# Another order of the work between in-projection and attention in a two-layer hybrid backbone

## What was changed

On TensorE the retention scores of two heads come first behind the last panel, then those of the other two, the key transposes, the products of decayed keys and values, the context scores, and the gMLP product, which runs while VectorE makes the states. VectorE takes its work in the matching order and norms the gate's input one panel earlier; the square root moves with it. ScalarE makes the high parts of key and queries at once and those of the first output weight panel behind the retention copies. GpSimd splits the queries once the key products are there and the first output weight panel after them. The decayed queries lie in the two weight slots of that panel, and the weighted scores are laid out anew, so that the buffers do not collide.

```diff
--- before.py
+++ after.py
@@ -108,15 +108,17 @@
         xT = sb("xT", [P, KC, NT])
-        St, _, qfb, _, _, kfb, _ = overlay([
-            ("St", [P, 5, 2, 2, HD], F32), ("zh01", [P, 256], F32), ("qfb", [P, 2, 2, NT], F32), ("zh67", [P, 2, NT], F32),
+        St, _, _, _, _, kfb, _ = overlay([
+            ("St", [P, 5, 2, 2, HD], F32), ("zh01", [P, 256], F32), ("zh25", [P, 4, NT], F32), ("zh67", [P, 2, NT], F32),
             ("zl01", [P, 2, NT], F32), ("kfb", [P, 6, 2, 256], F32), ("zl67", [P, 2, NT], F32)])
...
         zl = sb("zl", [P, KC, NT], F32R)
-        _, _, _, oc, _, _, _, gsq, _ = overlay([
-            ("raw_o", [P, 2, 2048], F32), ("wh0_o", [P, 2048], F32), ("wh1_o", [P, NT], F32), ("oc", [P, NT], F32),
-            ("wh1_p", [P, 512], F32), ("wl0_o", [P, 2048], F32), ("wl1_o", [P, NT], F32), ("gsq", [P, NT], F32),
+        _, qf_f, _, _, oc, _, qf_b, _, _, gsq, _ = overlay([
+            ("raw_o", [P, 2, 2048], F32), ("qf_f", [P, 2, NT], F32), ("wh0_o", [P, 512], F32), ("wh1_o", [P, NT], F32), ("oc", [P, NT], F32),
+            ("wh1_p", [P, 512], F32), ("qf_b", [P, 2, NT], F32), ("wl0_o", [P, 512], F32), ("wl1_o", [P, NT], F32), ("gsq", [P, NT], F32),
             ("wl1_p", [P, 512], F32)])
+        qfb = (qf_f, qf_b)
         raw = [sb(f"raw{i}", [P, 2048]) for i in range(2)]
@@ -170,15 +172,18 @@
                                 ("cu", [P, 2, NT], F32)]
-        mixers = mix_base + [("cvt", [P, 6, 256], F32), ("vT", [P, 3, NT], F32), ("rtmp", [P, 2, SX], F32),
-                             ("shuf", [P, SX], F32), ("cmst", [P, 2, 24], F32), ("raw_n", [P, 2048], F32)]
-        vtok, rg, aq, ak, rq, rk, cu, cvt, vT, rtmp, shuf, cmst, raw_n = overlay(mixers)
+        mixers = mix_base + [("cvt", [P, 6, 256], F32), ("vT", [P, 3, NT], F32), ("shuf", [P, SX], F32), ("rtmp", [P, 2, SX], F32),
+                             ("raw_n", [P, 2048], F32), ("cmst", [P, 2, 24], F32)]
+        vtok, rg, aq, ak, rq, rk, cu, cvt, vT, shuf, rtmp, raw_n, cmst = overlay(mixers)
...
         cmsq = vT[:, 0:2, :].rearrange("p a (t n) -> p (a t) n", n=256)
-        _, Pm, _, osb = overlay([
-            ("pad_p", [P, NT], F32), ("Pm", [P, 4, NT], F32), ("gn", [P, 2, NT], F32), ("osb", [P, 2, NT], F32)],
+        _, pm_x, _, _, osb = overlay([
+            ("cvt_r", [P, 6, 256], F32), ("pm_x", [P, 4, SX], F32), ("vT_p", [P, 256], F32), ("tmp_p", [P, 3, SX], F32),
+            ("osb", [P, 2, NT], F32)],
             under=[(n + "_r", s, d) for n, s, d in mix_base])
+        pm_c, = overlay([("pm_c", [P, 4, SC], F32)], under=[(n + "_c", s, d) for n, s, d in mix_base[:5]])
@@ -572,12 +577,12 @@
             lo_a(1, 1, slot=1)
-            with pool.Fori(2, NP_IN + 1) as a:
+            with pool.Fori(2, NP_IN) as a:
                 lo_a(a, 0)
...
                 if l:
-                    for a in range(A_IN[l] + 1, A_OUT[l] + 1):
+                    for a in range(A_IN[l] + 1, A_OUT[l]):
                         lo_a(a, 0, slot=int(a == A_IN[l] + 1))
@@ -589,18 +594,20 @@
                     for r in range(2):
-                        nc.gpsimd.tensor_tensor(qfb[:, d, r, 0:P * nq].rearrange("p (c n) -> p c n", n=P),
+                        nc.gpsimd.tensor_tensor(qfb[d][:, r, 0:P * nq].rearrange("p (c n) -> p c n", n=P),
                                                 rq[:, r, 0:P * nq].rearrange("p (c n) -> p c n", n=P),
...
                                                 ).then_inc(sem("qf_rdy"), 1)
-                pool.wait_ge(sem("qf_rdy"), 4 * l + 4)
-                pool.wait_ge(sem("loA"), 2 * A_OUT[l] + 2)
                 pool.wait_ge(sem(f"qk_hi{l}"), 1)
                 lo(akl, ak[:, :], akh, f"qk_lo{l}")
+                pool.wait_ge(sem("u_mm"), 3 * l + 3)
                 for q in range(4):
...
                     lo(aql[:, q, 0:W], aq[:, q, 0:W], aqh[:, q, 0:W], f"qk_lo{l}")
+                lo_a(A_OUT[l], 0)
+                lo_a(A_OUT[l], 1)
                 for n in range(ATT_AT[l], ATT_AT[l + 1]):
@@ -855,9 +862,9 @@
                         act.wait_ge(sem("use_a"), 2 * (a0 + p) + h + 1)
-                        if p == 0:
+                        if p == 0 or p + 1 == NP_IN:
                             pass
-                        elif l == 0 and p + 1 < NP_IN:
+                        elif l == 0:
                             hi_a(a0 + p + 1, h, "ld_in0", ld[p + 2])
@@ -889,7 +896,7 @@
                             nc.scalar.activation(tab[:, :, :], tab[:, :, :], ACT.Exp).then_inc(sem("tab_exp"), 1)
-                        if p == NP_IN - 1 and h == 0:
+                        if p == NP_IN - 2 and h == 1:
@@ -903,30 +910,33 @@
                     act.wait_ge(sem("ret_o"), 4 * l + 2 * s + r + 1)
-                    c0, n, bank = (0, SX, 0) if s == 0 else (SX, SC, 5)
+                    c0, n = (0, SX) if s == 0 else (SX, SC)
+                    bank = 5 if s or l else 0
                     copy(osb[0:64, r, c0:c0 + n], ps[0:64, bank + r, 0:n])
-                    last = copy(osb[64:128, r, c0:c0 + n], ps[64:128, bank + 1 - r, 0:n])
-                    if s or l:
-                        last.then_inc(sem(f"osb_rdy{l}"), 1)
-                cm_hi(0)
-                cm_hi(1)
+                    copy(osb[64:128, r, c0:c0 + n], ps[64:128, bank + 1 - r, 0:n]).then_inc(sem(f"osb_rdy{l}"), 1)
...
                 copy(akh, ak[:, :]).then_inc(sem(f"qk_hi{l}"), 1)
+                for q in range(4):
+                    copy(aqh[:, q, 0:W], aq[:, q, 0:W]).then_inc(sem(f"qk_hi{l}"), 1)
+                cm_hi(0)
+                cm_hi(1)
+                if l == 0:
+                    cm_hi(2)
                 copy_out(0, 0)
+                if l == 0:
+                    cm_hi(3)
                 copy_out(1, 0)
                 if l == 0:
-                    cm_hi(2)
-                    cm_hi(3)
                     copy_out(0, 1)
...
-                for q in range(4):
-                    copy(aqh[:, q, 0:W], aq[:, q, 0:W]).then_inc(sem(f"qk_hi{l}"), 1)
+                for h in range(2):
+                    hi_a(A_OUT[l], h, *PANEL_AT[A_OUT[l]][1:])
                 gn_jobs = [(r, c0, c1) for r in range(2) for c0, c1, s in parts(l == 0)]
@@ -1445,6 +1455,8 @@
                     for h in range(2):
+                        if p == NP_IN - 2 and h == 0:
+                            gate_norm(0)
                         if name in ("rk", "rq", "aq0", "aq1") or (name == "akav" and h == 0):
@@ -1462,8 +1474,10 @@
                             mod_add(J_IN + p - 1)
-                        if p > CV_AT:
-                            gate_norm(2 * (p - CV_AT - 1) + h)
+                        if p == NP_IN - 2 and h == 0:
+                            gate_norm(1)
+                        if p == NP_IN - 1 and h == 0:
+                            gate_norm(3)
                     if l == 0:
@@ -1508,8 +1522,8 @@
                     n = (SX, SC)[s]
-                    src = ps[:, (5, 6, 3, 4)[h], :] if s == 0 else ps[:, (7, 2)[h % 2], SC * (h // 2):SC * (h // 2) + SC]
-                    dst = Pm[:, h, 0:SX] if s == 0 else Pm[:, h, SX:NT]
+                    src = ps[:, (5, 6, 3, 4)[h], :] if s == 0 else ps[:, 5 + h % 2, SC * (h // 2):SC * (h // 2) + SC]
+                    dst = (pm_x, pm_c)[s][:, h, :]
                     V.scalar_tensor_tensor(dst.rearrange("p (c q) -> p c q", q=P), src.rearrange("p (c q) -> p c q", q=P), SCALE,
@@ -1536,23 +1550,25 @@
                 dve.wait_ge(sem("tab_rdy"), l + 1)
+                weigh(0, 0)
+                weigh(1, 0)
                 for c2 in range(3):
                     decayed_keys(c2)
-                weigh(0, 0)
-                weigh(1, 0)
+                weigh(2, 0)
+                weigh(3, 0)
+                states()
+                if l == 0:
+                    for h in range(4):
+                        weigh(h, 1)
                 dve.wait_ge(sem("cm_mm"), l + 1)
...
                 gate(1)
-                states()
-                weigh(2, 0)
-                weigh(3, 0)
                 gate_lo(0)
+                if l == 0:
+                    gate(2)
                 gate_lo(1)
                 if l == 0:
-                    gate(2)
                     gate(3)
-                    for h in range(4):
-                        weigh(h, 1)
                     gate_lo(2)
@@ -1900,45 +1916,42 @@
-                pe.wait_ge(sem("cm_vn"), l + 1)
+                def ret_scores(r, s):
+                    for i in range((4, 2)[s]):
+                        c = 4 * s + i
+                        for q in range(2):
+                            b, h = 64 * q, 2 * r + q
+                            at = P * i if s == 0 else SC * r + P * i
+                            last = MM(ps[:, (5, 6, 3, 4)[h] if s == 0 else 5 + q, at:at + P], rk[b:b + 64, r, P * c:P * c + P],
+                                      rq[b:b + 64, r, P * c:P * c + P], start=True, stop=True)
+                    last.then_inc(sem("ret_sc"), 2)
```

(55 more changed lines are left out.)

## The program it belongs to

```python
rq, rk, rv, rg, aq, ak, av, cu, cv = split_in(zx @ w_in[l])
ret_x, _, _ = retention_mixer(rq, rk, rv, rg, ret_decay_f[l], ret_decay_b[l], ret_norm_g[l], st_f, st_b, rope)
att_x = window_attention(q, k, av..., ck, cvv, attn_sink[l])
cm_x = chunk_gating(cu, cv, cm_norm_g[l], cm_w_s[l], cm_b_s[l])
x = x + mx[2] * (jnp.concatenate([ret_x, att_x, cm_x], axis=-1) @ w_out[l])
x = x + mx[5] * swiglu(modulate(rms_norm(x, norm2_g[l]), mx[3], mx[4]), w_gate[l], w_up[l], w_down[l])
...
# retention, per chunk of 128 and direction (forward and backward are added):
sc = einsum('bhqd,bhkd->bhqk', qi, ki) * intra
o = einsum('bhqk,bhkv->bhqv', sc, vi) + einsum('bhqd,bhdv->bhqv', qi * q_decay, s)
s = s * chunk_decay + einsum('bhkd,bhkv->bhdv', ki * k_decay, vi)
...
# gMLP gate, per chunk of 128 and group of 64 channels:
s = einsum('gpq,bcqgd->bcpgd', w_s, vn) + b_s.T[:, :, None]
return u * s
```

## Baseline

| what | value |
|---|---|
| median of 3 runs | 1833.65 us (1830.45 to 1837.69) |
| the profiled execution: its own time | 1832.44 us |
| the profiled execution: its span | 1830.5 us |
| TensorE matmul busy | 1632.7 us (89%) |
| VectorE busy | 827.1 us (45%) |
| ScalarE busy | 592.4 us (32%) |
| GpSimd busy | 614.8 us (34%) |
| chain that ended last, by engine | PE 74%, DVE 13%, ACT 5%, issue 5%, POOL 1% |

### Its profile

One profiled execution on the slowest core, in us unless ns is written; L12 is line 12 of the kernel. 1 busy time (PEld: TensorE's weight loads), 2 busy tenths in 40 slices (PEclk: granted clock), 3 DMA queues, 4 the chain that ended last, 5 costly groups with the idle time before them and its releaser, 6 DMA issues.

```text
span 1830.5 us, 25693 instructions
## 1 busy us (share of the span) xinstructions
PE 1632.7 (89%) x10030; PEld 1355.0 (74%) x10030; DVE 827.1 (45%) x1335; ACT 592.4 (32%) x1013; POOL 614.8 (34%) x331
## 2 busy tenths in 40 slices
PE   4799984778989999999999998996689789999997
PEld 2588763447777888888888887875357688988986
DVE  3642244662432232332223245435554667577675
ACT  4222124652253111111111116332652543443433
POOL 0822231002214232323232221233103287676771
PEclk8799987889989999999999998998889899999998
DMA  6554530000314322133333210131001333232221
GB/s 232 179 191 141 158 93 1 1 1 24 105 56 161 115 93 91 50 111 115 115 100 106 69 47 24 47 92 47 1 1 25 113 96 111 70 115 92 91 70 46
DMA packets 122197, 155.27 MB, mean 85 GB/s; under 512 B 20352, under 2 KB 89872, under 8 KB 122128
## 3 DMA queue, kind: packets, MB, share of 16 engines
q1 hardware_dynamic: 122128, 154.32, 26.3%
HBM read 152.21 MB, written 2.10 MB: 84 GB/s over the span
## 4 chain that ended last, share of the span: by engine, by line
PE 74%; DVE 13%; ACT 5%; issue 5%; SPq 2%; DMA 1%; POOL 1%; DVEq 0%; ACTq 0%; POOLq 0%
PE ps L1830 12%; PE ps L1831 12%; PE ps L1832 12%; PE ps L2140 3%; PE ps L2141 3%; PE ps L2142 3%; PE ps L2237 2%; PE ps L2239 2%; PE ps L2238 2%; PE ps L1755 2%; PE ps L2026 2%; PE ps L2252 2%; PE ps L2048 2%; PE ps L2254 2%; PE ps L2253 2%
## 5 line engine op out<-in xcount | busy, mean ns | idle before, releaser
L519 POOL TENSOR_TENSOR wl<-raw,wh 128x1024 fp32r<-128x1024 f32 (+1 forms) x182 | 364.3, 2010 | 741.9 <-ACT wh L641 741.7
L1830 PE MATMUL ps<-zh,wh 128*128 128x512 f32 x1248 | 434.8, 348 | 9.0 <-POOL zl L519 5.7
L1831 PE MATMUL ps<-zl,wh 128*128 128x512 f32 x1248 | 431.9, 346 | 0.0
L1832 PE MATMUL ps<-zh,wl 128*128 128x512 f32 x1248 | 428.3, 343 | 0.0
L1830 PEld LDWEIGHTS ps<-zh,wh 128*128 128x128 f32 x1248 | 236.1, 189 | 68.4 <-issue 28.9
L641 ACT ACTIVATE wh<-raw 128x1024 fp32r<-128x1024 f32 (+1 forms) x182 | 155.2, 868 | 331.0 <-PE ps L1832 240.0
L1832 PEld LDWEIGHTS ps<-zh,wl 128*128 128x128 f32 x1248 | 235.1, 188 | 30.8
L1831 PEld LDWEIGHTS ps<-zl,wh 128*128 128x128 f32 x1248 | 235.8, 189 | 28.1
L1688 DVE TENSOR_TENSOR hf<-gs,ps 128x512 f32<-128x512 f32 (+1 forms) x44 | 22.4, 550 | 269.9 <-ACT gs L1050 269.9
L519 POOL TENSOR_TENSOR wl_d<-raw_d,wh_d 128x1024 fp32r<-128x1024 f32 x42 | 100.3, 2411 | 117.4 <-ACT wh_d L641 117.3
L1707 DVE SCALAR_TENSOR_TENSOR xT<-ps,modcol,xT 128x512 f32<-128x512 f32 (+1 forms) x176 | 104.2, 616 | 63.3 <-PE ps L2142 61.9
(11 more groups left out here) (286 smaller groups left out, 2999.7 us busy)
## 6 DMA issues: line engine op xcount, KB each, us to landing
raw<-in_w_gate_dram SPq DMA_DIRECT2D x22, 1024.0 KB, 5.4
raw<-in_w_up_dram SPq DMA_DIRECT2D x22, 1024.0 KB, 7.2
raw_m<-in_w_mod_dram SPq DMA_DIRECT2D x22, 1024.0 KB, 5.0
raw_d<-in_w_down_dram SPq DMA_DIRECT2D x21, 1024.0 KB, 4.9
raw<-in_w_in_dram SPq DMA_DIRECT2D x14, 1024.0 KB, 5.4
raw<-in_w_mod_dram SPq DMA_DIRECT2D x11, 1024.0 KB, 5.8
raw_n<-in_w_mod_dram SPq DMA_DIRECT2D x9, 1024.0 KB, 5.1
raw<-in_w_out_dram SPq DMA_DIRECT2D x32, 256.0 KB, 4.4
```

The lines of the kernel that those rows point to most:

```text
L519: nc.gpsimd.tensor_tensor(dst, src, hi.bitcast(F32), ALU.subtract).then_inc(sem(done), 1)
L1830: MM(dst, wt_h[:, h, w], zh[:, k, c0:c1], start=(k == 0), stop=False)
L1831: MM(dst, wt_h[:, h, w], zl[:, k, c0:c1], start=False, stop=False)
L1832: last = MM(dst, wt_l[:, h, w], zh[:, k, c0:c1], start=False, stop=(k == KC - 1))
```

## Timing with the edit

The edit saved 2.6% of the run time.

The changed kernel takes 1785.76 us (median of 4, 1780.93 to 1789.07) against 1832.12 us for the kernel before on the same chip: ratio 0.9743, 95% interval 0.9725 to 0.976. The profiled execution's span is 1786.4 us against 1830.5.

A forecast was written before the change was run, and what follows sets the result against it. A chain through VectorE was taken to bound the stretch from in-projection to attention. Gains of 24 and 22 us sum to 46, less about 2 given back per layer: forecast 1791 us, 8 times in 10 between 1781 and 1804.

The forecast's parts named there:

- The chain through VectorE bounds the stretch: Between last in-projection matmul and first attention scores, TensorE mostly waits on a VectorE chain; layer 0: 252.96 to 304.07 us.
- the gMLP product and gates leave the way to the states: Before the states: the new order takes the product, both gates and the second scores' wait off the path.
- The query splits leave the end: End of the stretch before attention: GpSimd's query splits, 7.09 us in layer 0, run during states and values instead.
- Sizes: 24 and 22 us forecast: Attention's start after the in-projection: 24 us earlier in layer 0, near 280; 22 us earlier in layer 1, near 1265.
- the scores: Retention scores behind the last panel: 4.2 us in each layer, from 2.1 for the scores of two heads.
- The transposes, put at 1.0: Key transposes after the retention scores: 1.0 us on the chain in each layer.
- Keys and last key product, put at 4.9: After the transposes: decayed keys 3.7 us, then a last key product 1.2 us, in each layer.
- The context scores: After the last key product in layer 0, ahead of the gMLP product: 1 us.
- the values, put at 5: Retention values after the states in layer 1, last before attention: about 5 us.
- From the states to attention in layer 0: Product 4.3 us over the states' 4.2, values 6.4, context values about 2; attention starts near 280.
- Giving back 2 us a layer: Attention's start: first output weights' split on ScalarE ahead of the first exponentials should cost about 2 us a layer.
- The rival: Stretch before attention: serial order returns, no gain, about 1834 us; chances 0.04 within half a per cent, 0.01 slower.

## Looking back

### Why the prediction held, and where its terms were off

The main cause of the 46 us (1832.12 to 1785.76) is that the stretch between the last in-projection matmul and attention's first scores shrank from 51.1 to 24.4 us in layer 0 and from 41.7 to 17.6 in layer 1, because a serial chain over three engines was opened. In layer 0 TensorE's waiting there fell from 25.4 to 3.3 us. Undoing parts shows what each is worth, against the changed kernel's 1785.8 us (a second measurement of it gave 1782.5): with TensorE's and VectorE's order put back the kernel took 1812.1 us, 26.4 more; with the queries' splits put back behind the retention copies 1798.2, 12.4 more; with both of these and the gate's norm put back 1828.7, which is 0.25% below the kernel before.

- **The chain through VectorE bounds the stretch, and the gMLP product and gates leave the way to the states.** This held: the states began 10.4 us after the panels in layer 0, where before the key products alone had ended over 22 us after them. With nothing but the first two gates put back ahead of the states the kernel took 1798.5 us, 12.7 to 16.0 more, so half of the order's worth or somewhat more lies there; the rest, with scores and keys that wait neither for the product nor for the gates, was not taken apart. That TensorE "mostly waits" in this stretch was too strong: it was busy for 25.6 of 51 us.
- **The query splits leave the end.** This held. The splits cost 7.1 us of GpSimd at the end of layer 0's chain before; put back, they lengthened the stage by 8.9 and 7.1 us.
- **Sizes: 24 and 22 us forecast, 26.7 and 24.1 measured.** The term that was too large is the scores: 4.2 us forecast in each layer, 2.0 measured. It was taken from sixteen score matmuls of the kernel before that took 2.08 us at a granted clock of 0.50. The same trace has sixteen that took 1.16 us at 1.00, and after the change 32 took 1.99, at 1.00. The transposes, put at 1.0, added 0.6, because the decayed keys began before the last transposes were over; all twelve take 1.53 us in both kernels. Keys and last key product, put at 4.9, took 4.9. The context scores were put at 1 although as many matmuls had taken 2.08 before; they took 1.2. In layer 1 the values, put at 5, took 5.9. Attention in layer 0 began at 274.8 us instead of the forecast 280, but 2.6 of these 5.2 us had been gained ahead of the panels' end, by nothing that the prediction names.
- **From the states to attention in layer 0: TensorE's product, values and context values in a row.** The forecast sum is 13.7 us, and 14.0 were measured, but not on that path. TensorE's own part ended at 273.2 us, as the product took 2.84 instead of 4.3; the chain went on over VectorE's gates and ScalarE's copies, and TensorE waited for 1.5 us. That the sum came out is luck.
- **Giving back 2 us a layer, because ScalarE splits the first output weights ahead of the first exponentials.** This step failed. The two copies do stand in the chain (2.01 us), and the first exponential starts 4.9 us behind the first scores instead of 2.5. But before, ScalarE waited for VectorE between its exponentials (0.35 and 1.02 us); now six follow one another without a wait, and the fifth starts 8.2 us behind the first scores instead of 7.9. The second block's exponentials start 17.9 us behind them instead of 17.8 in layer 0, and 17.7 instead of 17.1 in layer 1. The delay is taken up by waits that were there before.
- **The rival, the serial order coming back through ScalarE's list and GpSimd's splits, did not come true, but a part of it did.** GpSimd's splits of the queries began at 260.8 us, once the key products were there, and ended at 268.0, well ahead of attention. ScalarE did hold the retention copies behind the gate's copies in layer 0: the first values were ready at 268.0, their copy began at 271.8, and attention waited 1.5 us for the copies. In layer 1 attention does not wait for them and began as the last values ended.
- **What looks like time given back.** In the first profile of the changed kernel attention was 3.6 and 6.3 us longer than before. In a second execution of the same kernel it took 284.9 and 176.8 us, against 287.2 and 176.6 before the change. TensorE's busy time for the same work was 247.6 and 148.6 us in the first profile and 240.8 and 144.3 in the second, at mean granted clocks of 0.88 and 0.85 against 0.92 and 0.86. So the loss belongs to one execution and not to the change. That the total came within 6 us of the forecast 1791 is partly luck: in the first profile the two stretches gave 4.8 us more than forecast, and attention lost 9.9 for this reason and not 4 for the one forecast.

The earlier norm of the gate's input, a part of the change, earned nothing that these runs can tell: with it put back the kernel took 1783.3 us, between two measurements of the changed kernel (1785.8 and 1782.5). About 4 us of the gain are not explained by the three parts that were put back; the traces place 3 of them in layer 1, where the gMLP product waited 4.9 us behind the panels in the kernel before and 1.8 with all three put back. The later split of the first output weights is the likely reason, and no run isolated it.

### What to carry to other kernels

When a stage has every engine about half busy or less, follow its stretch of the chain of waits and ask of each piece whether the next one needs its data or only its turn; a product that only had its turn is put under another engine's serial work, here under VectorE's states. Buffers may be what fixes such an order: the queries' splits could move ahead only once the decayed queries lay elsewhere. And before a loss elsewhere in the profile is explained, profile the same kernel again.

### What the hardware showed

A stage that lost most of its idle time also got faster matmuls. In the kernel before, sixteen score matmuls took 1.16 us, at a granted clock of 1.00, where they followed the gMLP product and the transposes without a pause, and 2.08 us, at 0.50, where TensorE had waited for 6.2 or 8.5 us: the two levels, 2.4 and 1.2 GHz. Two of these three rows:

```profile
262.42 1.16 PE L1935 MATMUL ps<-rq,rk 64*128 64x128 f32 x16
269.78 2.08 PE L1935 MATMUL ps<-rq,rk 64*128 64x128 f32 x16 [6.20 <-DVE rtmp L1487]
```

Over the whole stretch in layer 0, with TensorE busy 25.6 of 51 us, the mean granted clock was 0.77; with it busy 21.1 of 24.4 us it was 1.00. Some 4.5 us of the stage's gain in layer 0 are this difference in TensorE's busy time, though not all of it lay on the chain. The Trainium skill, TensorE: Matmul & The Clock Gate, Part 1 says that the throttled clock is the default and that activity releases it; the trace agrees, with 0.77 where TensorE waited half the time and 1.00 where it waited 3.3 of 24.4 us. The higher clock is not sure in each execution: the repeat of the same kernel was granted 0.93 over this stretch, and with only two gates moved back the 32 scores, ahead of those gates, took 3.61 us instead of 1.99.

VectorE was slower beside GpSimd in two places where it counted. The same rotation step of 128 by 512 values took 2.77 us in the kernel before, while GpSimd made the low part of a weight half, and 0.69 us with order, splits and norm put back in the changed kernel, where GpSimd was idle at that point. On the changed kernel's own chain in layer 0 a step of the first gate (L1501) took 1.55 us, while GpSimd made the last part of the queries' splits, and 0.69 in the second gate, after GpSimd had finished.
